# Building a gate matrix from one-hot rows token by token on VectorE instead of in groups of four on VectorE and GpSimd

## What was changed

VectorE handles each token by itself with operations whose two operands are columns of `kT`: one comparison for the first key, and twice a comparison with the second key times a part of the gate. The gate is split once a pass into a high part, rounded to f32r, and the rest. TensorE makes two f32r products a token, one with each part, and adds them in PSUM. GpSimd's loop is gone, and VectorE's loop is written out.

```diff
-        oneR = [wrows[:, 512 * g:512 * g + 512].rearrange("p (n c) -> p n c", c=P) for g in range(GD)]
-        oneB = [wrows[:, 2048 + 512 * g:2560 + 512 * g].rearrange("p (n c) -> p n c", c=P) for g in range(GD)]
-        oneA = [view(KT0 + 3 * PASS + 512 * g, 4, P) for g in range(2)]
+        oneA, oneH, oneL = ([wrows[:, 1536 * g + 512 * v:1536 * g + 512 * v + 512].rearrange("p (n c) -> p n c", c=P)
+                             for g in range(2)] for v in range(3))
+        gateH = arena[:, KT0 + 3 * PASS:KT0 + 4 * PASS].bitcast(F32R)
...
-                    def gate_rows(i, first):
...
-                            pool.tensor_tensor(oneA[g % 2], oneR[g].bitcast(F32),
-                                               arena[:, bass.ds(i * (4 * GD) + (KT0 + 2 * PASS + 4 * g), 4)].unsqueeze(2)
-                                               .broadcast_to([P, 4, P]), ALU.mult).then_inc(s["rows_ready"], 1)
...
-                            pe.wait_ge(s["rows_ready"], i * GD + (gb + g + 1))
+                            pe.wait_ge(s["one_ready"], i * GD + (gb + g + 1))
...
                             for q in range(4):
+                                pe.matmul(bank[4 + g][:, q * P:(q + 1) * P], oneA[g % 2][:, q, :], oneH[g % 2][:, q, :],
+                                          start=True, stop=False)
                                 mm = pe.matmul(bank[4 + g][:, q * P:(q + 1) * P], oneA[g % 2][:, q, :],
-                                               oneB[g][:, q, :].bitcast(F32), start=True, stop=True)
+                                               oneL[g % 2][:, q, :], start=False, stop=True)
...
+                    link(last)
+                    link(dve.tensor_copy(gateH, kT[:, 2, :]))
+                    link(dve.tensor_tensor(kT[:, 2, :], kT[:, 2, :], gateH.bitcast(F32), ALU.subtract))
...
-                    def one_hots(i, first):
-                        for g in range(GD):
-                            for v, dst in ((0, oneR), (1, oneB)):
...
-                                at = arena[:, bass.ds(i * (4 * GD) + (KT0 + v * PASS + 4 * g), 4)]
-                                last = dve.tensor_tensor(dst[g], iota[:, :].unsqueeze(1).broadcast_to([P, 4, P]),
-                                                         at.unsqueeze(2).broadcast_to([P, 4, P]), ALU.is_equal)
-                            last.then_inc(s["one_ready"], 1)
...
+                    for n in range(PASS // 4):
+                        if n >= 2:
+
+                            dve.wait_ge(s["one_used"], gb + n - 1)
+                        for q in range(4):
+                            at = 4 * n + q
+                            dve.tensor_scalar(oneA[n % 2][:, q, :], iota[:, :], kT[:, 0, at:at + 1], None, ALU.is_equal)
+                            dve.tensor_scalar(oneH[n % 2][:, q, :], iota[:, :], kT[:, 1, at:at + 1],
+                                              gateH[:, at:at + 1].bitcast(F32), ALU.is_equal, ALU.mult)
+                            last = dve.tensor_scalar(oneL[n % 2][:, q, :], iota[:, :], kT[:, 1, at:at + 1],
+                                                     kT[:, 2, at:at + 1], ALU.is_equal, ALU.mult)
+                        last.then_inc(s["one_ready"], 1)
```

More of the change, by code:

```diff
@@ L265, in build @@
             "sub_in", "s_done", "s_used", "gexp", "gready", "sel_ready", "selT_done", "one_ready",
-            "rows_ready", "eq_want", "eq_done", "u_hi", "u_lo", "v_hi", "h_hi", "gfull", "g_hi", "down_done",
+            "eq_want", "eq_done", "u_hi", "u_lo", "v_hi", "h_hi", "gfull", "g_hi", "down_done",
             "one_used", "g_used", "hu_done", "gelu_done", "gated", "fin_ready", "fin_out0", "fin_out1",
@@ L484, in _ @@
                     end(f"topk{l}{b0}")
-                    gb = dn * (PASS // 4)
-                    def gate_rows(i, first):
-                        for g in range(GD):
[L492 to L497, removed]
-                            pool.tensor_tensor(oneA[g % 2], oneR[g].bitcast(F32),
-                                               arena[:, bass.ds(i * (4 * GD) + (KT0 + 2 * PASS + 4 * g), 4)].unsqueeze(2)
-                                               .broadcast_to([P, 4, P]), ALU.mult).then_inc(s["rows_ready"], 1)
-                    gate_rows(0, True)
-                    with pool.Fori(1, PASS // (4 * GD)) as i:
-                        gate_rows(i, False)
                     end(f"gbuild{l}{b0}")
@@ L1878, in _ @@
                         dve.wait_ge(s["selT_done"], 2 * t.get("dense", 0) + tb + 1)
-                        dve.tensor_copy(kT[:, :, tb * P:(tb + 1) * P],
-                                        bank[4 + tb][:, 0:384].rearrange("p (v t) -> p v t", v=3))
+                        last = dve.tensor_copy(kT[:, :, tb * P:(tb + 1) * P],
+                                               bank[4 + tb][:, 0:384].rearrange("p (v t) -> p v t", v=3))
+                    link(last)
+                    link(dve.tensor_copy(gateH, kT[:, 2, :]))
+                    link(dve.tensor_tensor(kT[:, 2, :], kT[:, 2, :], gateH.bitcast(F32), ALU.subtract))
                     end(f"topk{l}{b0}")
@@ L1883, in _ @@
                     gb = ps_ * (PASS // 4)
-                    def one_hots(i, first):
-                        for g in range(GD):
-                            for v, dst in ((0, oneR), (1, oneB)):
-                                if not first:
-                                    dve.wait_ge(s["one_used" if v else "rows_ready"], i * GD + (gb + g + 1 - GD))
-                                at = arena[:, bass.ds(i * (4 * GD) + (KT0 + v * PASS + 4 * g), 4)]
-                                last = dve.tensor_tensor(dst[g], iota[:, :].unsqueeze(1).broadcast_to([P, 4, P]),
-                                                         at.unsqueeze(2).broadcast_to([P, 4, P]), ALU.is_equal)
-                            last.then_inc(s["one_ready"], 1)
-                    one_hots(0, True)
-                    with dve.Fori(1, PASS // (4 * GD)) as i:
-                        one_hots(i, False)
+                    for n in range(PASS // 4):
[9 more added lines that the diff above has]
+                        last.then_inc(s["one_ready"], 1)
                     end(f"gbuild{l}{b0}")
```

## The computation

```python
def peer_ffn(h, wq, subkeys, u_tab, v_tab):
    def block(hb):                                   # 128 tokens
        q = (hb @ wq).reshape(PEER_BLOCK, PEER_HEADS, 2, PEER_DK // 2)
        s = jnp.einsum('thpd,hpnd->thpn', q, subkeys)
        top_s, top_i = lax.top_k(s, PEER_TOPK)
        ...                                          # best 16 of 16 x 16 sums, per head
        idx = jnp.take_along_axis(cand_i, pos, axis=-1)   # idx = 128 * first key + second key
        g = jax.nn.softmax(best_s, axis=-1)
        a = jax.nn.gelu(jnp.einsum('td,thkd->thk', hb, u_tab[idx]), approximate=False)
        return jnp.einsum('thk,thkd->td', (g * a), v_tab[idx])
    ...
```

## Where the time went without the edit

| what | value |
|---|---|
| time, median of 3 runs | 6383.62 us (6371.7 to 6383.87) |
| the profiled execution's own time | 6386.16 us |
| its span in the profile | 6384.5 us |
| busy: TensorE (PE), its weight loads (PEld) | 5205.3 us, 4488.5 us |
| busy: VectorE (DVE), ScalarE (ACT), GpSimd (POOL) | 3889.6 us, 2024.8 us, 2117.9 us |
| VectorE's comparisons of the build (L1892), 384 in three passes | 388.3 us busy |
| granted TensorE clock, 1739 to 1873 us (the first build) | 0.82 |

### Profiler output for the unedited kernel

One profiled execution on the slowest core, in us unless ns is written; L12 is line 12 of the kernel. 1 busy time (PEld: TensorE's weight loads), 2 busy tenths in 40 slices (PEclk: granted clock), 3 DMA queues, 4 the chain that ended last, 5 costly groups with the idle time before them and its releaser, 6 DMA issues. The chain is left out here.

```text
span 6384.5 us, 89691 instructions
## 1 busy us (share of the span) xinstructions
PE 5205.3 (82%) x30378; PEld 4488.5 (70%) x30378; DVE 3889.6 (61%) x7139; ACT 2024.8 (32%) x3264; POOL 2117.9 (33%) x1956
## 2 busy tenths in 40 slices
PE   7757887699579999759999985598769957987785
PEld 3556676699469999648999654467659946976675
DVE  1472352744785788795688516614274478577797
ACT  1120241244134444224444212213214413432232
POOL 0000020111484344376244200001111138558764
PEclk9868788899789999879999996597889978999998
DMA  5000012377115789305788820010226720578897
GB/s 216 27 0 27 23 35 94 114 227 234 64 35 209 291 323 357 140 0 179 253 328 342 298 98 7 0 48 22 89 100 227 227 91 21 204 266 277 316 359 278
DMA packets 230185, 1029.18 MB, mean 161 GB/s; under 512 B 44360, under 2 KB 44408, under 8 KB 164888
## 3 DMA queue, kind: packets, MB, share of 16 engines
q1 hardware_dynamic: 109440, 662.75, 29.5%
q0 software_dynamic: 120608, 364.84, 15.7%
HBM read 981.01 MB, written 46.43 MB: 161 GB/s over the span
## 5 line engine op out<-in xcount | busy, mean ns | idle before, releaser
L983 PEld LDWEIGHTS PS<-hS,wS 128*128 128x128 f32 x9216 | 1175.0, 194 | 121.6 <-DVE wS L1906 79.8
L983 PE MATMUL PS<-hS,wS 128*128 128x256 f32 x9216 | 1198.8, 286 | 75.2 <-DVE wS L1906 65.1
L998 PE MATMUL PS<-wS,gS_ 128*128 128x512 f32 x4608 | 1143.8, 397 | 88.3 <-ACT wS L1271 50.6
L451 POOL DMA_INDIRECT arena<-in_experts,arena x512 | 789.8, 1543 | 940.2 <-DVE arena L1936 554.1
L998 PEld LDWEIGHTS PS<-wS,gS_ 128*128 128x128 f32 x4608 | 845.7, 190 | 274.1 <-DVE gS_ L1956 61.6
L934 PE MATMUL PS<-hS,wS 128*128 128x256 f32 x6144 | 741.7, 284 | 100.5 <-ACT wS L1212 100.5
L934 PEld LDWEIGHTS PS<-hS,wS 128*128 128x128 f32 x6144 | 741.3, 193 | 100.8 <-issue 100.8
L1936 DVE SCALAR_TENSOR_TENSOR arena<-arena 128x1024 f32<-128x1024 f32 x508 | 650.5, 1281 | 80.1 <-DMA arena<-in_experts,arena 72.6
L437 POOL DMA_INDIRECT arena<-hx,arena x512 | 579.4, 1132 | 215.5 <-issue 155.1
L1906 DVE TENSOR_TENSOR wS<-ring,wS 128x1024 fp32r<-128x1024 f32 x384 | 468.8, 1221 | 202.2 <-ACT wS L1255 201.9
L1866 DVE TENSOR_TENSOR wS<-ring,wS 128x1024 fp32r<-128x1024 f32 x256 | 313.3, 1225 | 424.6 <-ACT wS L1212 424.6
(11 more groups left out here) (284 smaller groups left out, 6547.8 us busy)
## 6 DMA issues: line engine op xcount, KB each, us to landing
ring<-in_experts SPq DMA_DIRECT2D x384, 1024.0 KB
ring<-in_experts SPq DMA_DIRECT2D x256, 512.0 KB
ring<-in_wcat SPq DMA_DIRECT2D x80, 1024.0 KB
ring<-in_wq SPq DMA_DIRECT2D x40, 1024.0 KB
hx<-arena POOLq DMA_DIRECT2D x256, 128.0 KB, 4.3
arena<-xs POOLq DMA_DIRECT2D x34, 512.0 KB, 7.6
arena<-in_rpb POOLq DMA_DIRECT2D x96, 128.0 KB, 2.6
xs<-arena POOLq DMA_DIRECT2D x20, 512.0 KB, 2.9
```

The source lines that it names most:

```text
L451: pool.indirect_dma_start(out=vX[:, first % NV, :], out_offset=None, in_=d["experts"].rearrange("l c p (h f) -> (l c p h) f", h=2), in_off ...
L983: mm = pe.matmul(bank[c % 2][:, 0:PASS], u[:, k, :], hS[:, h, k, :], start=(part == 0 and k == 0), stop=(part == 2 and k == KD - 1))
L998: mm = pe.matmul(bank[4 + 2 * tb + h], gS_[:, 2 * (c % 2) + g, tb * P:(tb + 1) * P], wS[:, 2 + v, 512 * h:512 * h + 512], start=(start and ...
```

## On the chip

The edit cost 2.4% of the run time.

The changed kernel takes 6541.69 us (median of 8 runs, 6527.96 to 6548.15) against 6383.82 us before (8 runs): 158 us more, a ratio of 1.0242 with a 95% interval of 1.0229 to 1.0256. The profiled execution took 6537.34 us, its span 6535.8 us.

A forecast was written before the change was run, and what follows sets the result against it. VectorE was taken to bound the gate matrix build: 2.8 us a group, 179 us a pass against 129.4, about 50 us more, 150 us over three passes. That gave 6530 us, between 6430 and 6660.

The forecast's parts named there:

- 2.8 us a group: Gate matrix build: VectorE's twelve operations for four tokens, 4 x 0.20 + 8 x 0.25 us, against 2.02 us before.
- An operation that reads one scalar per partition: Gate matrix build: four of VectorE's twelve 128x128 operations a group, each holding VectorE 0.20 us.
- One that reads two: Gate matrix build: eight of VectorE's twelve operations a group, from SBUF, estimated at 0.25 us each; 0.34 from PSUM.
- The way to the other side: VectorE's build: scalar reads hide, 0.14 us an operation, 108 us a pass, kernel 6318 us; chance of faster 0.11.
- TensorE's eight products for four tokens: Gate matrix build: eight records a group of the size that fill 91.6 us of a stage, fitting beside VectorE.
- The gate's split: Two operations on the gate ahead of the build stage, costing about a microsecond a pass.
- Taking GpSimd out frees no time: Gate matrix build: GpSimd's 94.8 us product runs beside VectorE, so removing it gains nothing unless VectorE's work shrinks.
- The range: Whole kernel: between 6430 and 6660 us, the top being all eight two-scalar operations at PSUM's 0.34 us.

## Looking back

### Why the prediction was right

The main cause: VectorE bounds the build of the gate matrix before and after, and the twelve short operations of the change take 2.83 us for four tokens where two long ones took 2.02. Over 64 groups and three builds that is 156 of the 158 us by which the kernel became slower. The prediction named this cause, 2.8 us a group and 6530 us; 6541.69 us was measured.

- *An operation that reads one scalar per partition: 0.20 us from its start to the next.* Taken from an operation elsewhere in the kernel; 0.19 us in the changed build.
- *One that reads two: 0.25 us, an estimate* between the one-scalar operation and a slower one that reads PSUM. Measured 0.25 to 0.26 us. No row gave the 0.25, so that it fits so well is in part luck; adding the difference of the two prices read, 0.14 us without a scalar and 0.20 with one, a second time would have given 0.26. This term carries the loss: with one of TensorE's two products a token left out the kernel took 6538.65 us, and with constants in place of the scalars on top of that 6306.07. A scalar costs 0.060 us, and the bare operation 0.14 us.
- *The way to the other side, that reading scalars would hide behind the operation in front, with 6318 us.* It doesn't hide: each scalar moved the next start by 0.060 us. The 6306.07 us of the run with constants shows that without this cost the time would indeed have been near there.
- *TensorE's eight products for four tokens fit beside VectorE.* They fit, by less than forecast: the prediction took the size of the products from before, at a granted clock of 0.82, and the clock fell to 0.50. They then filled 124 us of a build in place of 90. Dropping half of them left the time where it was (ratio to before 1.0246 against 1.0242), so the clock cost nothing.
- *The gate's split costs about a microsecond a build.* Its two operations and their waits lie between the last copy, which ends at 1744.29 us, and the first comparison at 1745.23.
- *Taking GpSimd out frees no time unless VectorE's own work shrinks.* This step was wrong, without harm to the sum. VectorE's two comparisons were slow because GpSimd ran beside them: with GpSimd's product left out they took 0.60 us each and not 1.01, and the kernel 6223.96 us. The change got these 52 us a build, and spent them and 52 more. The sum came out because it compared whole stretches: 129.4 us from a build with GpSimd at work, and prices of the new operations from a stretch in which GpSimd was idle, near 1223 us of the kernel before. That the stretch was one without GpSimd was luck, as the prediction gave GpSimd no part in VectorE's times.
- *The range, 6430 to 6660 us.* Its top was said to be all eight operations with two scalars at 0.34 us; that sum gives 4 x 0.20 + 8 x 0.34 = 3.52 us a group and about 6671 us. The lower end has no sum.

The two parts of the change, told apart: with GpSimd's product moved to VectorE in groups of four tokens, the kernel took 6387.28 us, a ratio to before of 1.0004 (0.9992 to 1.0016). All of the loss came with the other part, the work token by token with the gate in two parts. These two were not run apart; by the measured prices the operation for the low part, 4 x 0.26 = 1.04 us of a group's 2.83, is more than the loss of 0.81 us a group.

The Trainium skill, page "VectorE: DVE Perf Modes", section "The TRN2 errata — SBUF-src ops pay a fixed extra latency per instruction", says that each VectorE instruction on SBUF pays a fixed cost between instructions, and advises operands of 512 elements or more. The traces agree: a product of 128x1024 with one scalar took 0.75 us in the kernel before,

```profile
L1317 DVE TENSOR_SCALAR arena<-arena,small 128x1024 f32<-128x1024 f32 x22 | 15.8, 746 | 18.5 <-ACT small L1042 18.5
```

and as many elements in eight operations of 128x128 with one scalar each take 8 x 0.19 = 1.52 us in the changed build. Cutting up the comparison of two tensors did not by itself lose time here: it took 0.60 us on 128x512 with GpSimd's product left out, and four operations with constants, which have only one tensor to read, take 4 x 0.14 = 0.56 us. With one scalar each the four take 4 x 0.19 = 0.76 us.

### What to carry to other kernels

Price a short VectorE operation by the distance between starts in a stretch like the one planned, and count the scalars per partition that it reads: here one cost 0.06 us, nearly half of a bare operation on 128x128, and 20 of them for four tokens, 1.2 us, outweighed the 0.8 us that were gained. When a helper engine is taken out, look for what it slowed: the bounding operation, 1.01 us each with records of 0.68 and of 1.5 us, held 0.41 us of interference. The gain is kept only if VectorE doesn't take over as much work: with GpSimd's product on VectorE, in long operations, the kernel came out even at 6387.28 us.

### What the runs showed of the hardware that was not expected

- A VectorE operation lasts longer than it holds the engine: with constants in place of the scalars each is recorded at 0.21 to 0.29 us and the next starts after 0.14 us. Busy times of lines that alternate, 87.5, 87.4 and 71.8 us in one build of 181 us, therefore add up to more than the stretch, 246.7 us.
- A second arithmetic step in the operation is free: with constants, compare alone and compare and multiply both start 0.14 us apart. The second scalar is not.
- GpSimd's 128x512 product raised VectorE's comparison of two tensors from 0.60 to 1.01 us on the mean. The slowing went both ways: in the first build before, GpSimd's products mostly took 1.49 us beside the comparisons, and the last one, behind their end, 1.04 us.
- TensorE's granted clock was 0.81 to 0.85 in builds with one f32 product a token (the kernel before, and the run with GpSimd's product on VectorE) and 0.50 in all builds with f32r products, also in the one with GpSimd's product left out, where TensorE was busy for 69.4 of 76.5 us. The stretch in front of the first build stood at 0.74 in the kernel before and in the changed one, and the stretch behind it, in which the experts stream through TensorE, at 1.00. Why the clock differs was not tried; as VectorE set the pace, it cost nothing here.
